# Behind the experts, a token tile is turned ahead of the next tile's sums on TensorE

### What is the reference?

```python
def moe_ffn(h, w_router, b_router, w_gu, b_gu, w_down, b_down):
    ...
    y_rows = lax.map(expert_block, ...)            # includes the gate and b_down
    y = jnp.zeros((T, D), h.dtype).at[row_tok].add(y_rows.reshape(n_rows, D).astype(h.dtype))
    return y.reshape(B, S, D)

# end of the first block: S = 512 tokens, D = 1024
    x = x + moe_ffn(rms_norm(x, ffn_norm_g[l]), ...)
    return rms_norm(x, final_norm_g)

# start of the second block
    h = modulate(rms_norm_2(x, g_pre_mix[i]), shift_m, scale_m)
    p = h @ w_in[i]
```

### What does the change do?

In the loop over the tiles on TensorE, the bias and the sums of tile t+1 stood ahead of the turning of tile t; they now stand behind it. The matrix products are the same ones, and nothing changes on the other engines.

```diff
@@ def moe_exit, block.tensor @@
             gated_rows(0)
             for t in range(NT):
-                if t + 1 < NT:
-                    if t + 1 >= 2:
-                        biased(t + 1)
-                    gated_rows(t + 1)
                 if t >= 2:
                     pe.wait_ge(whole_made.sem, whole_made.at(t - 1))
                     pe.wait_ge(shifted.sem, shifted.at(t - 1))
                 pe.wait_ge(scaled.sem, scaled.at(t + 1))
                 for h in range(2):
                     for k in range(4 * h, 4 * h + 4):
                         last = T.matmul(ps[2 * (t % 2) + h][:, k % 4 * P:(k % 4 + 1) * P], Z[:, t, k * P:(k + 1) * P], turner[t][:, :],
                                         start=True, stop=True)
                     last.then_inc(turned.sem, 1)
+                if t + 1 < NT:
+                    if t + 1 >= 2:
+                        biased(t + 1)
+                    gated_rows(t + 1)
```

### What did one profiled run look like?

The page is one execution under the profiler, slowest core; times in us unless marked ns, Lnnn a source line. Parts: engine busy times, 40 slices in busy tenths (PEclk is TensorE's granted clock), DMA queues, the critical chain, the costliest instruction groups (busy, mean ns, idle before and its releaser), DMA issues. The chain is left out here.

```text
span 2849.2 us, 44654 instructions
## 1 busy us (share of the span) xinstructions
PE 2635.1 (92%) x18026; PEld 2160.9 (76%) x18026; DVE 1881.7 (66%) x1864; ACT 1432.4 (50%) x1517; POOL 633.3 (22%) x247
## 2 busy tenths in 40 slices
PE   7988887999999999999999979979789799899998
PEld 6768757788888888888888748756488677888887
DVE  5574345899999999999999843447845533422234
ACT  4342333677777777777777642335434222522222
POOL 0003001444444444444444220000043000000000
PEclk9989998999999999999999989989999899999999
DMA  5343222899999999999999853331010223122221
GB/s 190 121 148 130 89 69 100 338 384 383 382 382 383 384 382 383 381 384 384 383 383 383 334 210 118 143 112 52 12 40 4 76 111 109 70 104 92 101 90 44
DMA packets 112279, 595.89 MB, mean 209 GB/s; under 512 B 12144, under 2 KB 13936, under 8 KB 65200
## 3 DMA queue, kind: packets, MB, share of 16 engines
q1 hardware_dynamic: 95200, 538.74, 48.2%
q0 software_dynamic: 7056, 25.69, 2.9%
q10 hardware_dynamic: 9888, 29.50, 2.7%
HBM read 568.72 MB, written 25.17 MB: 208 GB/s over the span
## 5 line engine op out<-in xcount | busy, mean ns | idle before, releaser
L1210 DVE TENSOR_TENSOR weights_low<-weight_ring,weights_high 128x2048 fp32r<-128x2048 f32 x384 | 865.5, 2285 | 54.5 <-ACT weights_high L1156 54.5
L1156 ACT CAST weights_high<-weight_ring 128x2048 fp32r<-128x2048 f32 x384 | 726.7, 1909 | 179.6 <-PE psum L1065 145.5
L1025 POOL TENSOR_SCALAR rank_onehot<-iota,members 128x128 bf16<-128x128 f32 x132 | 444.9, 3380 | 1.0 <-issue 0.2
L351 DVE TENSOR_TENSOR w_low<-weight_ring,w_high 128x2048 fp32r<-128x2048 f32 (+1 forms) x92 | 213.1, 2317 | 330.5 <-ACT w_high L346 330.1
L346 ACT CAST w_high<-weight_ring 128x2048 fp32r<-128x2048 f32 (+1 forms) x86 | 162.6, 1891 | 283.6 <-PE psum L378 143.6
L1065 PE MATMUL psum<-weights_high,expert_x_high 128*128 128x512 f32 x1024 | 278.5, 394 | 2.9 <-DVE expert_x_low L1214 2.9
L1065 PE MATMUL psum<-weights_low,expert_x_high 128*128 128x512 f32 x1024 | 274.6, 390 | 0.0
L1065 PE MATMUL psum<-weights_high,expert_x_low 128*128 128x512 f32 x1024 | 273.9, 390 | 0.0
L1019 POOL DMA_INDIRECT expert_x<-hidden,index x33 | 89.7, 2718 | 782.6 <-DVE index L1205 589.5
L1065 PEld LDWEIGHTS psum<-weights_low,expert_x_high 128*128 128x128 f32 x1024 | 192.9, 188 | 40.2
L1065 PEld LDWEIGHTS psum<-weights_high,expert_x_low 128*128 128x128 f32 x1024 | 192.6, 188 | 39.9
(11 more groups left out here) (539 smaller groups left out, 4953.7 us busy)
## 6 DMA issues: line engine op xcount, KB each, us to landing
weight_ring<-in_w_gu SPq DMA_DIRECT2D x256, 1024.0 KB, 8.9
weight_ring<-in_w_down SPq DMA_DIRECT2D x128, 1024.0 KB, 8.9
weight_ring<-in_w_in SPq DMA_DIRECT2D x35, 1024.0 KB, 4.9
weight_ring<-in_w_ada SPq DMA_DIRECT2D x24, 1024.0 KB, 4.8
weight_ring<-in_w_ffn_in SPq DMA_DIRECT2D x22, 1024.0 KB, 4.8
expert_table<-expert_y ACTq DMA_DIRECT2D x32, 512.0 KB, 9.3
weight_ring<-in_w_ffn_out SPq DMA_DIRECT2D x11, 1024.0 KB, 4.8
weight_ring<-in_w_out SPq DMA_DIRECT2D x8, 1024.0 KB, 4.9
```

The costliest lines, as they stand in the source:

```text
L351: self.m.nc.vector.tensor_tensor(low, w, high.bitcast(F32), ALU.subtract).then_inc(self.ready.sem, 1)
L1025: last = nc.gpsimd.tensor_scalar(oc[:, t, :], iota[:, :], members[:, t, e], None, ALU.is_equal)
L1156: nc.scalar.copy(high[:, n % 4, :], slot(n)).then_inc(rounded.sem, 1)
L1210: V.tensor_tensor(low[:, n % 4, :], slot(n), high[:, n % 4, :].bitcast(F32), ALU.subtract).then_inc(ready.sem, 1)
```

### What were the times without the change?

| | before |
|---|---|
| median of 3 runs | 2856.04 us (2853.45 to 2862.97) |
| the profiled execution, own time | 2850.96 us |
| its span | 2849.2 us |
| PE busy | 2635.1 us (92%) |
| DVE busy | 1881.7 us (66%) |
| ACT busy | 1432.4 us (50%) |
| mean granted TensorE clock | 0.963 |

### What happened to the run time?

The kernel now needs 1.1% more time.

The changed kernel takes 2888.93 us (median of 3 runs, 2885.18 to 2889.09), 32.9 us more than before. The ratio is 1.0106, with a 95% interval of 1.0075 to 1.0136. It was timed again later, with 6 runs beside 11 of the kernel before: 2887.34 against 2857.00 us, a ratio of 1.0105 (1.0080 to 1.0130), or 30.3 us more.

The account below looks back on a forecast made before the run. TensorE was taken to bound the kernel at the change; 20.3 us of serial chain plus 6 to 8 us of slow clock made some 27 us, so 2883 us was forecast, range 2872 to 2893.

Parts of the forecast that it names:

- TensorE is what bounds the stage: In the tile loop before the change, TensorE runs turnings and sums back to back, about 8.2 us per tile.
- The serial chain: Tiles 0 to 3: norm, turning, bias and sums now follow one another, so tile 3 is turned 20.3 us later.
- The two lengths of the norm: From a tile's add to its scaled identity: 4.9 us for tile 0 and the last, 6.5 us for those between.
- The half clock: TensorE work behind three new gaps of 5 to 6.5 us runs slow, adding 6 to 8 us.
- 3 x 1.5: Three turnings behind new idle gaps each take 1.5 us longer, at a granted clock of 0.56.
- about 1 us each: The first sums behind the three slow turnings probably lose about 1 us each to the clock.
- What follows the last turning: The stretch behind the turning of tile 3 keeps its length, adding nothing.
- The way to no loss: Sums of tiles 1 to 3 wait on gathered rows, hiding the waits: about 2857 us; within 0.3% had chance 0.03.

### Why the change is slower, and what of the prediction held

The main cause: TensorE runs its instructions in order, and the change puts one that has to wait (the turning of a tile, which needs the tile's norm from VectorE and ScalarE) ahead of work that could have run (the sums of the next tile). Between tile 0's add and the first matmul of the next stage the kernel took 33.2 us before and 62.9 us after, 29.6 us more. Of these, 20.4 us are lost overlap, and 9.2 us are matmuls at half clock behind the idle gaps.

The Trainium skill, "TensorE: Matmul & The Clock Gate", section "Step-by-step: what each phase is for", says that TensorE may load weights early but that "MATMULs themselves stay in program order". The trace agrees: the sums of tile 1, which in the kernel before ran straight on from those of tile 0 and so were ready at 1667.2 us, started at 1675.76 us, behind the turning of tile 0 that had waited until 1672.18 us.

**TensorE is what bounds the stage, and the norm ran beside the next tile's sums.** It held. Before, the turning of tile 1 at 1680.39 us, the bias and the sums of tile 3 at 1682.26 and 1683.32 us and the turning of tile 2 at 1688.58 us followed with no gap. With only the turning of tile 0 put ahead, the stage grew by 8.6 us and the later tiles again ran back to back, but for 0.2 us.

**The serial chain costs 20.3 us.** This chain of norm, turning, bias and sums at full clock held almost exactly, tile by tile and not only in its sum. With the gaps filled by needless products, so that the clock stayed at 1.00 up to the last turning but the order was that of the change, the stage took 53.6 and 53.7 us in two traces: 20.4 us more than before. Its four turnings started 5.0, 18.8, 33.9 and 47.4 us behind the start of tile 0's add; the forecast had 5.0, 18.9, 33.8 and 47.1 us. The two lengths of the norm held as well: the wait from add to turning was 5.0 us for tile 0 and 6.6 us for tiles 1 and 2, where ScalarE also shifts the tile before (1.49 us, at 1685.48 us in the changed kernel). When the turning was made to wait for the weighed row alone (its scales left out), the four waits fell from 23.4 to 10.5 us and the stage from 62.9 to 47.9 us with the order kept. It is the length of the wait that costs.

**The half clock adds 6 to 8 us.** The mechanism was right; this is the term that was too small. Up to the last turning's start, for which it was forecast, it measured 8.7 us (56.0 us with the change, 47.4 us with the gaps filled); the other 0.5 us of the 9.2 lie behind it. Both of its parts fell short. The three turnings behind new gaps cost 5.0 us and not 3 x 1.5 (11.2 us, where with the gaps filled three take 6.15 us): the one slow turning to be seen before the change had a mean granted clock of 0.56, while the new ones ran at 0.50 and took 3.6 to 3.8 us against 1.95 to 2.05. The sums behind them cost 3.5 us where "about 1 us each" makes 3; here the sum came out near by luck, since the single figures are 0.8 us for tile 1, 2.7 us for the bias and sums of tile 2 (2.08 for 1.13 and 7.20 for 5.42), and nothing for tile 3. That a half clock can reach so far was to be seen in the trace of the kernel before: behind an idle stretch of 6.2 us ahead of the first bias, TensorE worked at 0.50 from 1656.19 to 1663.5 us, 7.3 us long.

```profile
1656.00:1660.00 4.00, 3.81 (x9) 1.28 (x9) 2.52 (x2) 1.45 (x1) 3.39 (x3) 0.50 1.02 392
1660.00:1663.50 3.50, 3.50 (x5) 1.44 (x6) 0.97 (x1) 0.00 (x0) 2.59 (x4) 0.50 0.99 389
1663.50:1672.00 8.50, 8.50 (x21) 3.61 (x19) 3.33 (x6) 2.87 (x6) 5.50 (x6) 1.00 0.98 355
```

**What follows the last turning keeps its length.** It held to 0.3 us: from the last turning's start to the next stage's first matmul it took 1730.09 - 1723.25 = 6.8 us, 6.5 us before.

**The time.** 2883 us was forecast, 27 us over before. It came to 2888.9 us, 32.9 us over, inside the range of 2872 to 2893; when timed again with more runs the difference was 30.3 us. The stage grew by 29.6 us, so 2.6 us of the gap between forecast and result lie in it, most of them the clock's. The other 3.3 us lie within the spread of the rest of the kernel: the unchanged code took 1148.8 us from the next stage's first matmul to the end in one trace and 1155.4 us in another.

**The way to no loss**, that late gathered rows would hide the waits, did not occur. The sums of every tile started right behind the turning or the bias ahead of them (tile 1's at 1675.76 us, behind a turning from 1672.18 us on that took 3.79 us), and the waits view puts none of TensorE's waits in the stage on a transfer.

### What carries over to other kernels?

On an engine that works in order, put what is ready ahead of what must wait; the independent work of the next tile belongs between a tile's last input and the instruction that needs its result. To price a swap the wrong way, add up the chain that is now serial from the durations at full clock, and then add the clock: the three new idle gaps made the work behind them run at half speed for 3 to 9 us each. Look for the length of such stretches in the whole trace, as it varies. Compare such a change over its own stage, between two instructions that bracket it, since whole spans of the same code differed here by 6 us.

### What did the runs show of the hardware?

- In the four gaps of the changed kernel (5.0 to 6.7 us) the clock fell inside the gap. In the first gap of the changed kernel the granted clock was 1.00 up to 1669.0 us, 1.8 us behind the last matmul, and 0.50 from 1670.6 us on. In shorter gaps it could read 1.00 to the end while the work behind them ran slow: in the kernel before, the 3.3 us ahead of the last turning read 1.00 and the turning 0.56; with the turning made to wait for the weighed row alone, the first gap of 2.6 us read 1.00 and the turning behind it 0.63. So a full clock in a gap did not say here that the work behind it would run at full speed.

```profile
1690.50:1693.80 3.30, 0.02 (x1) 0.00 (x0) 2.45 (x8) 2.55 (x7) 0.00 (x0) 1.00 0.00 0
```

- The Trainium skill, "TensorE: Matmul & The Clock Gate", section "What's actually happening", says that "the default state is throttled, and activity releases the throttle", and gives two states, 1.2 and 2.4 GHz. The trace agrees: its stretches read 0.50 or 1.00, or between them where the clock changed within the stretch, and it rose while TensorE worked.
- How long the half clock lasted behind a gap varied in one execution. Behind gaps of 5.0, 6.6 and 6.7 us the means of the stretches put the return to full clock at 5, 9 and 3.4 us into the work. Behind the fourth gap, of 5.1 us, it did not come within the stage: the clock still read 0.50 when the next stage's first matmul ran at 1730.09 us, and up to 1735.3 us. Both traces of the changed kernel had the same pattern to 0.1 us. What sets it was not tried.
- Small products kept the clock up: 36 or 50 passes of 128x128 on the identity, with waits of 1.0 us behind them, held it at 1.00 over the whole 53.7 us in one trace; in the other the mean was 0.98 over 53.6 us, as it fell in the last idle stretch, of 4.2 us, behind the last turning. With waits of 2.6 to 2.7 us and no such products, three of four turnings took 3.1 to 3.5 us, at granted clocks of 0.57 to 0.63, and one 2.0 us, at 1.00.
